# Moving the S5 output work of a two-layer encoder trunk from its attention stage into its key stage

## The chip, the cores and the metric

The kernel runs on the 8 cores of one Trainium2 chip. Every core gets the whole sequence it may see and computes 128 of the 1024 output rows; no core talks to another. The metric is the device time of the slowest core in microseconds (us). In a core, TensorE (PE, with its weight loads as PEld), VectorE (DVE), ScalarE (ACT), GpSimd (POOL) and SyncE (SP, which here only issues DMAs) run their own instruction streams in order and meet at semaphores.

## What is computed

One even and one odd residual layer over 16 learned meta rows and 1024 frames of width 1024. The change lies in the even layer:

```python
def _even_layer(h, ...):
    z = _rmsnorm(h, norm_g) @ w_in
    q, k, v, g_sb, u, g_ssm = split(z)
    q = _rmsnorm(q.reshape(bsz, L, SB_HEADS, HEAD_DIM), q_g)
    k = _rmsnorm(k.reshape(bsz, L, SB_HEADS, HEAD_DIM), k_g)
    y_sb = _stick_breaking(q, k, v).reshape(bsz, L, SB_WIDTH) * silu(g_sb)
    y = gelu(_s5_scan(u, log_dt, a_re, a_im, b_re, b_im, c_re, c_im, d_skip))
    y = y * sigmoid(y @ w_glu + b_glu)
    y_ssm = y * silu(g_ssm)
    return concat([y_sb, y_ssm]) @ w_out
```

Stick-breaking attention has 8 heads of 64: for each query row sigmoid(z) times a running product of sigmoid(-z) over the later keys. The odd layer is a windowed attention of 16 heads.

## The kernel before

The program is four stages: input, key, attention, odd. Each is one block, and a block ends with a barrier of all engines, so no engine begins the next stage before the last engine has ended this one. Within a block the order on each engine is the order in which the code is written; PSUM is used as a ring of banks, and PE waits for the bank that it fills to be emptied (`ring.wait_free`: entry n waits for entry n-8, as there are eight banks).

**The key stage** (`key_stage`) makes the values, then keys and queries in 16 units: units 0 to 2 are the first pair of key heads in three column pieces, 3 to 5 the second pair, 6 to 9 the four query tiles (208 columns), 10 to 15 the other keys (352 columns). A unit u goes through all engines:

- PE: `mm` u, 24 matmuls into a bank (L230);
- DVE: `keep(u)` scales it out of the bank (L1035);
- ACT: the squares (L1016), their rounding (L1018), for some units the rounding of a later weight tile (L209), and then the root of the unit before (L1027);
- POOL: the rest of the squares (L932); PE: `ms` u, their mean over a head (L985, L986);
- DVE: `finish(u-1)`, a reciprocal (L1139) and a product (L1141), and then `keep(u+1)`.

The table `order` sets the order on PE and ACT: `mm` u+1 stands ahead of `ms` u. Beside the first units DVE runs the S5 state recurrence; it sets `vc_done` when the states are there. From them PE makes the S5 outputs in four parts, `y` 0 to 3, of 16 accumulations over two or two matmuls each (L966, L969). In the kernel before `y` 0 stands between `mm` 15 and `ms` 15 and `y` 1 to 3 behind `ms` 15.

**The attention stage** (`attention_stage`) takes 12 tiles i of 128 query rows: `score(i)` on PE (L1243), two sigmoids on ACT (L1359, L1362), a scan and a product on DVE (`running`, L1436 and L1444), transposes on PE (`turn`, L1267), their copies on ACT (L1377), and the sums over the values on PE (`weigh`, L1295). A thirteenth small piece is the "edge" (meta keys), scored in one bank for all tiles. Before, this stage also holds the rest of the S5 work: POOL clears the block-diagonal query tiles `q_diagonal` and `q_meta`, DVE copies the queries into them (L1426, L1427), and only then does PE score tile 0; ACT applies the GELU to `y` 1 to 3 (L1161, in the key stage to `y` 0), PE turns the rows (`turn_rows`, L1233), DVE copies them to `yT` (L1432); near the end PE multiplies by `w_glu` (`glu()`, L1318, placed ahead of the last two tiles' transposes), ACT takes the sigmoid (L1393) and DVE applies the gate in two products (L1476, L1478). The rounding of three weight tiles for the odd stage (L209 on ACT, L216 on POOL) runs beside it.

Of the kernel before, what the change touches and what calls it, by code (L numbers as in the profile page):

```python
# [21 lines left out]
ALU = mybir.AluOpType  # L22
ACT = mybir.ActivationFunctionType
# [822 lines left out]
def key_stage(nc, m, a, area):  # L846
# [8 lines left out]
    m.yq = [m.rows[:, TC * P * i:TC * P * (i + 1)].rearrange("p (j n) -> p j n", j=TC) for i in range(2)]  # L855
# [26 lines left out]
    index = plan.index
    m.y_ring, m.y_index, m.y_parts = ring, index, m.sem("y_parts")
# [26 lines left out]
    with nc.Block() as block:  # L910
        @block.sync
        def _(sp):
# [3 lines left out]
            send_tiles(m, sp, NT0)  # L916

        @block.gpsimd
        def _(pool):
# [7 lines left out]
            for u, (kind, p, c) in enumerate(units):  # L927
# [6 lines left out]
                while rested < NT0 and rested in rounded_after(u):  # L934
                    rest_tile(m, pool, rested)
                    rested += 1

        @block.tensor
        def _(pe):
            for key in order:  # L940
# [14 lines left out]
                elif key[0] == "y":  # L955
# [15 lines left out]
                    last.then_inc(ring.filled, 1)  # L971
                elif key[0] == "mm":
# [17 lines left out]
        def _(act):  # L990
# [6 lines left out]
            for key in [k for o in order if o != late for k in ((late, o) if o == ("ms", 1) else (o,))]:  # L997
# [30 lines left out]
            y_rows(m, act, 0)  # L1028

        @block.vector  # L1030
        def _(dve):
# [110 lines left out]

            dve.wait_ge(vc_done, 1)
# [5 lines left out]
            for u in range(first + 1, len(units)):  # L1149
                keep(u)  # L1150
                finish(u - 1)
            finish(len(units) - 1)


def y_rows(m, act, kk):

    n = m.y_index["y", kk]
    m.y_ring.wait_filled(act, n)
    rows = m.yq[kk % 2][0:NYC].rearrange("p j (g e c) -> p e g j c", e=2, c=GC)
    for e, done in enumerate((m.y_parts, m.y_ring.emptied["gelu"])):  # L1160
# [11 lines left out]
def attention_stage(nc, m, a, area):  # L1172
    wglu = area.take("w_glu_sb", 4 * 512).rearrange("p (k n) -> p k n", k=4)
    yT = area.take("yT", 4 * NQ).rearrange("p (k n) -> p k n", k=4)
    sg = area.take("glu", 4 * NQ)
    qd = area.take("q_diagonal", NTL * P).rearrange("p (t n) -> p t n", t=NTL)
    qm = area.take("q_meta", NPAIR * EW).rearrange("p (t n) -> p t n", t=NPAIR)
# [24 lines left out]
    for kk in range(4):  # L1202
        plan.add(("y", kk), "dve")
# [994 lines left out]
```

## Time and profile before

| | |
|---|---|
| three timed runs | 484.27 us median (482.96 to 501.2) |
| the profiled execution | 488.13 us; span of its slowest core 486.4 us (core 7), of the fastest 477.3 us |
| PE busy, share of the span | 405.7 us, 83% |
| DVE | 341.9 us, 70% |
| ACT | 209.9 us, 43% |
| POOL | 68.3 us, 14% |

All rows below are of core 7 in that execution, in microseconds from its span's start; its key stage ends at about 288.0 us and its attention stage at about 363.9 us. Busy time says what an engine did, not what the stage waited for: that is read from the idle time in front of an instruction, which the rows give in brackets with the instruction that ended it. "PEclk" is the share of TensorE's full clock that was granted.

### The profile page before, as it was taken

What the parts mean: (1) busy time and instruction counts of PE and PEld (TensorE: products, weight loads), DVE (VectorE), ACT (ScalarE), POOL (GpSimd) and SP (SyncE); (2) the same over time, 40 slices, a digit from 0 to 9 for tenths busy, and PEclk for the clock granted to TensorE, in tenths of its full rate; (3) what the DMA queues carried; (4) which work ended last, traced back from release to release, by engine and by line L of the source; (5) the groups of instructions that cost most, each with busy time, mean ns of one, the idle gap of its engine ahead of it and who ended that gap; (6) DMA issues with size and microseconds to landing.
All of it is one profiled execution on the core that took longest, in us unless ns stands there. A gap on an engine that the chain in (4) does not pass through costs nothing. (4 is left out here: it accounts for less than half of the span.)

```text
span 486.4 us, 7627 instructions; the slowest of 8 cores (477.3 to 486.4 us)
## 1 busy us (share of the span) xinstructions
PE 405.7 (83%) x3003; PEld 367.7 (76%) x3003; DVE 341.9 (70%) x697; ACT 209.9 (43%) x378; POOL 68.3 (14%) x73
## 2 busy tenths in 40 slices
PE   0898792876979998799699878999988779899777
PEld 0898792776979998799699645566777679889467
DVE  7764778895059999555556744799935998976790
ACT  5743401325640300444432414777533456647720
POOL 1000003300220030137532110111000220000000
PEclk9999897759889999799889997899998778888868
DMA  7984258833036020013200004010008555942021
GB/s 210 327 299 140 88 177 103 199 102 122 1 37 116 35 86 1 1 44 88 88 1 0 1 26 148 0 46 1 2 1 249 211 173 174 291 142 87 1 86 44
DMA packets 16852, 48.06 MB, mean 99 GB/s; under 512 B 5504, under 2 KB 6016, under 8 KB 16672
## 3 DMA queue, kind: packets, MB, share of 16 engines
q1 hardware_dynamic: 15472, 43.24, 28.6%
q0 software_dynamic: 768, 2.16, 3.4%
q10 hardware_dynamic: 576, 2.16, 1.3%
q8 instruction: 24, 0.39, 0.3%
q14 instruction: 12, 0.10, 0.1%
HBM read 43.69 MB, written 2.69 MB: 95 GB/s over the span
## 5 line engine op out<-in xcount | busy, mean ns | idle before, releaser
L230 PE MATMUL wide<-x_hi,w_hi_a 128*128 128x352 f32 (+1 forms) x224 | 75.3, 336 | 30.4 <-DVE w_lo_a L216 30.4
L230 PE MATMUL wide<-x_lo,w_hi_a 128*128 128x352 f32 (+1 forms) x224 | 74.4, 332 | 0.0
L230 PE MATMUL wide<-x_hi,w_lo_a 128*128 128x352 f32 (+1 forms) x224 | 74.1, 331 | 0.0
L230 PEld LDWEIGHTS wide<-x_hi,w_hi_a 128*128 128x128 f32 x224 | 47.7, 213 | 31.3 <-DVE w_lo_a L216 17.8
L1139 DVE RECIPROCAL squares<-squares 128x352 f32<-128x352 f32 (+1 forms) x16 | 34.0, 2127 | 29.6 <-ACT squares L1027 29.6
L209 ACT ACTIVATE w_hi_a<-w_raw_a 128x1024 fp32r<-128x1024 f32 x32 | 33.2, 1048 | 42.1 <-DMA w_raw_a<-w_even 18.6
L230 PEld LDWEIGHTS wide<-x_hi,w_lo_a 128*128 128x128 f32 x224 | 47.8, 214 | 0.0
L230 PEld LDWEIGHTS wide<-x_lo,w_hi_a 128*128 128x128 f32 x224 | 47.8, 213 | 0.0
L216 POOL TENSOR_TENSOR w_lo_a<-w_raw_a,w_hi_a 128x1024 fp32r<-128x1024 f32 x13 | 31.2, 2409 | 70.5 <-ACT w_hi_a L209 70.5
L952 PE MATMUL wide<-w_hi_a,x_hi 128*128 128x256 f32 (+1 forms) x104 | 31.2, 300 | 7.7 <-DVE k_or_s L1035 4.6
L216 DVE TENSOR_TENSOR w_lo_a<-w_raw_a,w_hi_a 128x1024 fp32r<-128x1024 f32 x19 | 23.6, 1243 | 13.9 <-ACT w_hi_a L209 13.8
L952 PE MATMUL wide<-w_lo_a,x_hi 128*128 128x256 f32 (+1 forms) x104 | 31.1, 299 | 0.0
L952 PE MATMUL wide<-w_hi_a,x_lo 128*128 128x256 f32 (+1 forms) x104 | 30.9, 297 | 0.0
L1016 ACT ACTIVATE squares<-k_or_s 128x352 f32<-128x352 f32 x12 | 6.0, 497 | 55.7 <-DVE k_or_s L1035 55.3
L1243 PE MATMUL wide<-k_or_s,q_diagonal 128*128 128x512 f32 (+2 forms) x48 | 26.8, 688 | 3.4 <-DVE q_diagonal L1427 3.4
L952 PEld LDWEIGHTS wide<-w_hi_a,x_hi 128*128 128x128 f32 (+1 forms) x104 | 20.8, 200 | 8.2 <-DVE k_or_s L1035 4.8
L1436 DVE TENSOR_TENSOR_SCAN stick<-stick,zero 128x896 f32<-128x896 f32 (+2 forms) x12 | 25.7, 2144 | 1.2 <-ACT stick L1359 1.2
L216 DVE TENSOR_TENSOR w_lo_b<-w_raw_b,w_hi_b 128x1024 fp32r<-128x1024 f32 x16 | 20.3, 1298 | 5.5 <-ACT w_hi_b L209 5.5
L932 POOL TENSOR_TENSOR squares_lo<-squares,squares_hi 128x352 fp32r<-128x352 f32 (+1 forms) x16 | 13.8, 863 | 65.0 <-ACT squares_hi L1018 61.1
L458 POOL DMA_DIRECT2D v_or_u<-u_reorder x16 | 9.0, 571 | 84.8 <-DMA u_reorder<-uT 71.0
L952 PEld LDWEIGHTS wide<-w_hi_a,x_lo 128*128 128x128 f32 (+1 forms) x104 | 20.9, 201 | 0.0
L1655 PE MATMUL wide<-w_hi_b,split_x 128*128 128x256 f32 (+1 forms) x80 | 18.3, 324 | 3.1 <-DVE w_lo_b L216 3.1
(366 smaller groups left out, 1097.8 us busy)
## 6 DMA issues: line engine op xcount, KB each, us to landing
w_raw_a<-w_even SPq DMA_DIRECT2D x24, 512.0 KB, 4.4
w_raw_b<-w_odd SPq DMA_DIRECT2D x12, 512.0 KB, 4.9
ca<-x_rows SPq DMA_DIRECT2D x8, 512.0 KB, 10.4
w_raw_a<-w_odd SPq DMA_DIRECT2D x6, 512.0 KB, 4.9
w_raw_b<-wo_odd SPq DMA_DIRECT2D x5, 512.0 KB, 4.0
x_ring<-x_cols SPq DMA_DIRECT2D x3, 704.0 KB, 9.5
k_or_s<-x_cols SPq DMA_DIRECT2D x3, 704.0 KB, 12.8
w_raw_a<-wo_even SPq DMA_DIRECT2D x4, 512.0 KB, 8.7
```

Source lines behind the costliest of these rows:

```text
L209: act.activation(m.split[m.split_of[i]][0], m.stage[m.stage_of[i]], ACT.Copy).then_inc(m.w_hi, 1)
L216: eng.tensor_tensor(lo, m.stage[m.stage_of[i]], hi.bitcast(F32), ALU.subtract).then_inc(lo_done(m, i)[0], 1)
L230: ins = nc.tensor.matmul(out, w[:, k], x[:, k, cols], start=(k == 0 and n == 0), stop=(k == KD - 1 and n == 2))
L458: pool.dma_start(m.uj[GC * j:GC * j + GC, 8 * t0:8 * t1, :], u_dram[t0:t1].rearrange("t (g c) j s -> j c (t g) s", c=GC)[j]).then_inc(u_mo ...
L932: pool.tensor_tensor(squares_lo[:, 0:w], squares[u % 2][:, 0:w], squares_hi[u % 2][:, 0:w].bitcast(F32), ALU.subtract).then_inc(sq_split, 1)
L952: last = nc.tensor.matmul(out, x[:, k, cols], w[:, 0:2, k, :], start=(k == 0 and j == 0), stop=(k == KD - 1 and j == 2))
L1016: act.activation(squares[u % 2][:, 0:w], dst, ACT.Square).then_inc(squared, 1)
L1139: dve.reciprocal(r, r).then_inc(inverted, 1)
L1243: nc.tensor.matmul(z[:, c], qd[:, i, :], m.kT[:, i // 3, c], start=True, stop=True, skip_group_check=True)
L1436: return dve.tensor_tensor_scan(back, back, zero.broadcast_to((P, n)), first, ALU.mult, ALU.add)
L1655: last = nc.tensor.matmul(out, x[:, k, c], w[:, :, k, :], start=(first and k == ks[0] and j == 0), stop=(k == KD - 1 and j == 2), skip_gro ...
```

## The change

All of the S5 output work goes into the key stage. In `order`, `y` 0 to 3 stand behind `mm` 3 and ahead of `mm` 4. The transposes ("turn" 0 and 1 behind `ms` 4, 2 behind `ms` 5, 3 behind `ms` 6) and the two halves of the product with `w_glu` ("glu" 0 and 1 behind `ms` 8) become entries of the same ring of eight banks. ACT applies the GELU to `y` 0 and 1 behind unit 3's squares and to `y` 2 and 3 behind the root of unit 4, and takes the gates' sigmoid between units 9 and 10. DVE copies the turned rows behind `finish(4)` (two), `finish(5)` and `finish(6)`, applies the gates behind `finish(10)` and places the queries behind `finish(11)`. POOL clears the query tiles behind unit 4's rest; SP loads `w_glu` behind the stage's last weight tile, into the place of the S5 tables. The attention stage starts with its masks and `score(0)`; its edge's sigmoids stand behind tile 1's and no longer behind tile 0's; `glu()` and its gate leave its end.

```diff
-        else:
-            order.append(("y", 0))
         if i > first:
             order.append(("ms", i - 1))
-    order += [("y", kk) for kk in range(1, 4)]
+        order += {first: [("y", kk) for kk in range(4)], first + 2: [("turn", 0), ("turn", 1)],
+                  first + 3: [("turn", 2)], first + 4: [("turn", 3)], first + 6: [("glu", 0), ("glu", 1)]}.get(i, [])
...
+            ring.wait_filled(sp, index["y", 3])
+            sp.dma_start(wglu, a["w_glu"]).then_inc(glu_loaded, 16)
...
+                if u == first + 1:
+                    ring.wait_filled(pool, index["y", 3])
+                    pool.memset(m.qd, 0.0).then_inc(cleared, 1)
+                    pool.memset(m.qm, 0.0).then_inc(cleared, 1)
...
+                elif key[0] == "turn":
+                    kk = key[1]
+                    ring.wait_free(pe, n)
+                    ring.wait_emptied(pe, index["y", kk])
+                    for j in range(TC):
+                        last = nc.tensor.transpose(ring.bank(n)[:, NYC * j:NYC * j + NYC], yq[kk % 2][0:NYC, j, :],
+                                                   m.ident[0:NYC, 0:NYC])
+                    last.then_inc(ring.filled, 1)
+                elif key[0] == "glu":
+                    pe.wait_ge(glu_loaded, 16)
+                    ring.wait_emptied(pe, index["turn", 3])
+                    ring.wait_free(pe, n)
...
+            y_late = [("y", 2), ("y", 3)]
+            for key in [k for o in order if o != late and o not in y_late
+                        for k in ((late, o) if o == ("ms", 1) else (y_late[0],) if o == ("turn", 0) else
+                                  (y_late[1],) if o == ("turn", 1) else (o,))]:
...
+                    ring.wait_filled(act, index["y", 3] if kk else n)
+                    if kk >= 2:
+                        ring.wait_filled(act, index["turn", kk - 2])
...
+                if u == first + 2:
+                    keep_turned(0)
+                    keep_turned(1)
+                elif u == first + 3:
+                    keep_turned(2)
+                elif u == first + 4:
+                    keep_turned(3)
+                elif u == first + 8:
+                    apply_glu()
+                elif u == first + 9:
+                    place_queries()
...
-            pe.wait_ge(q_placed, 2)
-            pe.wait_ge(masks_ready, 1)
             score(0)
-            for kk in range(4):
-                turn_rows(kk)
             score(1)
-            yring.wait_emptied(pe, yindex["y", 3])
             score_edges()
             for i in range(NTL + 2):
                 if i + 2 < NTL:
                     score(i + 2)
-                elif i + 2 == NTL:
-                    glu()
```

How the instructions stand at three places. First PE in the key stage, from the last matmul of `mm` 5 into `mm` 6; before:

```order
L230 MATMUL wide<-x_hi,w_lo_a 128x352
L985 MATMUL wide<-squares_hi,headmean 128x352 [waits emptied_act_61,sq_split_68]
L986 MATMUL wide<-squares_lo,headmean 128x352
L230 MATMUL wide<-x_hi,w_hi_a 128x208 [waits emptied_act_61,w_lo_pool_3]
L230 MATMUL wide<-x_lo,w_hi_a 128x208
```

and now (L989 are the transposes of `y` 0 and 1):

```order
L230 MATMUL wide<-x_hi,w_lo_a 128x352
L1015 MATMUL wide<-squares_hi,headmean 128x352 [waits emptied_dve_62,sq_split_73]
L1016 MATMUL wide<-squares_lo,headmean 128x352
L989 MATMUL wide<-ident,s_rows 128x26 [waits emptied_gelu_63]
L989 MATMUL wide<-ident,s_rows 128x26 x7
L989 MATMUL wide<-ident,s_rows 128x26 [waits emptied_gelu_63]
L989 MATMUL wide<-ident,s_rows 128x26 x7
L230 MATMUL wide<-x_hi,w_hi_a 128x208 [waits emptied_gelu_63,w_lo_pool_3]
```

The first matmul of `mm` 6 waited for a bank that ACT's own work empties; now its bank is that of `y` 2, which the GELU empties.

Second ACT, from the squares of unit 5 to the root of unit 5; before:

```order
L1016 ACTIVATE squares<-k_or_s 128x352 [waits emptied_dve_62,finished_58]
L1018 ACTIVATE squares_hi<-squares 128x352 [waits squared_57]
L209 ACTIVATE w_hi_a<-w_raw_a 128x1024 [waits w_loaded_4,filled_60]
L1027 ACTIVATE squares<-wide,eps 128x352 [waits filled_60]
L1016 ACTIVATE squares<-qT 128x208 [waits emptied_dve_62,finished_58]
L1018 ACTIVATE squares_hi<-squares 128x208 [waits squared_57]
L209 ACTIVATE w_hi_a<-w_raw_a 128x1024 [waits w_loaded_5,filled_60]
L1027 ACTIVATE squares<-bank,eps 128x352 [waits filled_60]
```

and now (L1069 writes the GELU of `y`, L1060 is the root):

```order
L1060 ACTIVATE squares<-wide,eps 128x352 [waits filled_60]
L1069 ACT_TABLE_LOAD [waits filled_60]
L1069 ACTIVATE s_rows<-wide 26x4x8x16 [waits filled_60]
L1069 ACTIVATE s_rows<-wide 26x4x8x16
L1069 ACTIVATE s_rows<-wide 26x4x8x16 [waits filled_60]
L1069 ACTIVATE s_rows<-wide 26x4x8x16
L1049 ACTIVATE squares<-qT 128x208 [waits emptied_dve_62,finished_58]
L1051 ACTIVATE squares_hi<-squares 128x208 [waits squared_57]
L209 ACTIVATE w_hi_a<-w_raw_a 128x1024 [waits w_loaded_5,filled_60]
L1060 ACT_TABLE_LOAD
L1060 ACTIVATE squares<-wide,eps 128x352 [waits filled_60]
```

Between two roots stand the four GELU halves and two table loads. The same holds at `y` 0 and 1 (a load ahead of them, one ahead of the root of unit 3) and at the gates' sigmoid (ahead of it, and ahead of the root of unit 9).

Third DVE, from `finish(10)` to `keep(13)`; before:

```order
L1139 RECIPROCAL squares<-squares 128x352 [waits emptied_act_61]
L1141 SCALAR_TENSOR_TENSOR k_or_s<-k_or_s,params_sb,squares 128x352 [waits inverted_59]
L1035 TENSOR_TENSOR k_or_s<-wide,inverse_root 128x352 [waits filled_60]
L1139 RECIPROCAL squares<-squares 128x352 [waits emptied_act_61]
L1141 SCALAR_TENSOR_TENSOR k_or_s<-k_or_s,params_sb,squares 128x352 [waits inverted_59]
L1035 TENSOR_TENSOR k_or_s<-wide,inverse_root 128x352 [waits filled_60]
```

and now:

```order
L1191 SCALAR_TENSOR_TENSOR k_or_s<-k_or_s,params_sb,squares 128x352 [waits inverted_59]
L1201 TENSOR_TENSOR x_ring<-x_ring,ca 128x832 [waits emptied_act_61]
L1204 TENSOR_TENSOR mix<-mix,x_ring 128x832 [waits glu_steps_67]
L1085 TENSOR_TENSOR k_or_s<-wide,inverse_root 128x352 [waits filled_60]
L1189 RECIPROCAL squares<-squares 128x352 [waits emptied_act_61]
L1191 SCALAR_TENSOR_TENSOR k_or_s<-k_or_s,params_sb,squares 128x352 [waits inverted_59]
L1211 COPY u_query<-qT 64x4x16 [waits finished_58,cleared_68]
L1212 COPY ca<-qT 64x12x64
L1211 COPY u_query<-qT 64x4x16
L1212 COPY ca<-qT 64x12x64
L1085 TENSOR_TENSOR k_or_s<-wide,inverse_root 128x352 [waits filled_60]
```

The gate's two products and the four copies of the queries stand between a unit's `finish` and the next `keep`.

## Rows read from the trace of the kernel before

**Rows 1.** Windows view: stretch, length, busy PE, PEld, DVE, ACT, POOL, PEclk, DMA, GB/s
```profile
216.50:288.00 71.50, 64.96 (x443) 56.84 (x441) 39.95 (x39) 25.50 (x48) 25.22 (x19) 0.95 0.10 30
228.50:231.33 2.83, 2.83 (x26) 2.66 (x24) 2.79 (x3) 0.00 (x0) 1.93 (x1) 1.00 0.00 0
233.60:238.11 4.51, 4.51 (x26) 4.33 (x25) 3.22 (x3) 1.09 (x4) 2.36 (x1) 0.62 0.22 67
307.30:353.40 46.10, 42.74 (x464) 30.30 (x463) 45.58 (x40) 32.91 (x48) 7.25 (x3) 0.98 0.04 13
```
**Rows 2.** Timeline of DVE at the key stage's end: start, us, what [idle before <-releaser]
```profile
268.76 0.52 DVE L1035 TENSOR_TENSOR k_or_s<-wide,inverse_root 128x352 f32<-128x352 f32 x1
270.87 2.35 DVE L1139 RECIPROCAL squares<-squares 128x352 f32<-128x352 f32 x1 [1.59 <-ACT squares L1027]
...
273.76 0.52 DVE L1035 TENSOR_TENSOR k_or_s<-bank,inverse_root 128x352 f32<-128x352 f32 x1
...
281.15 0.58 DVE L1141 SCALAR_TENSOR_TENSOR k_or_s<-k_or_s,params_sb,squares 128x352 f32<-128x352 f32 x1
```
**Rows 3.** Timeline of ACT: the root of unit 4
```profile
227.87 0.54 ACT L1027 ACTIVATE squares<-wide,eps 128x352 f32<-128x352 f32 x1
```
**Rows 4.** Timeline of ACT: the switch from root to GELU
```profile
277.66 1.28 ACT L1161 ACT_TABLE_LOAD   x1
278.95 1.20 ACT L1161 ACTIVATE s_rows<-wide 26x512 f32<-26x512 f32 x2
```
**Rows 5.** Timeline of PE: first and last group of y 1 to 3 (12 accumulations)
```profile
276.98 0.43 PE L966 MATMUL wide<-ca,s_query 128*58 128x128 f32 x2
...
287.60 0.41 PE L969 MATMUL wide<-x_ring,u_query 128*26 128x128 f32 x4
```
**Rows 6.** Timeline of DVE: keep of units 4, 5, 6 and 10
```profile
220.37 0.53 DVE L1035 TENSOR_TENSOR k_or_s<-wide,inverse_root 128x352 f32<-128x352 f32 x1 [3.29 <-PE wide L230]
...
225.37 0.52 DVE L1035 TENSOR_TENSOR k_or_s<-wide,inverse_root 128x352 f32<-128x352 f32 x1
...
231.33 0.37 DVE L1035 TENSOR_TENSOR qT<-wide,inverse_root 128x208 f32<-128x208 f32 x1
...
249.91 0.52 DVE L1035 TENSOR_TENSOR k_or_s<-wide,inverse_root 128x352 f32<-128x352 f32 x1
```
**Rows 7.** Timeline of PE: ms 6, and the last matmul of mm 10
```profile
233.33 0.36 PE L985 MATMUL wide<-squares_hi,headmean 128*128 128x208 f32 x1 [1.99 <-POOL squares_lo L932]
...
249.24 0.33 PE L230 MATMUL wide<-x_hi,w_lo_a 128*128 128x352 f32 x1
```
**Rows 8.** Groups by line, 288 to 364 us, of steps that move: busy us, mean ns
```profile
L1318 PEld LDWEIGHTS wide<-yT,w_glu_sb 128*128 128x128 f32 x32 | 5.6, 190 | 0.0
...
L1432 DVE COPY yT<-bank 128x208 f32<-128x208 f32 x4 | 2.1, 530 | 5.8 <-PE bank L1233 5.8
...
L1427 DVE COPY q_diagonal<-qT 64x768 f32<-64x768 f32 x2 | 1.1, 547 | 0.0
L1478 DVE TENSOR_TENSOR mix<-mix,glu 128x832 f32<-128x832 f32 x1 | 1.0, 1027 | 0.0
```
**Rows 9.** Timeline of DVE in the attention stage: first instruction, second tile, last tile
```profile
288.37 0.06 DVE L1414 MEMSET zero<- 128x1 f32 x1 [6.64 <-PEq L910]
...
307.30 2.16 DVE L1436 TENSOR_TENSOR_SCAN stick<-stick,zero 128x960 f32<-128x960 f32 x1 [0.32 <-ACT stick L1359]
...
351.68 1.22 DVE L1444 TENSOR_TENSOR weights<-weights,stick 128x1024 f32<-128x1024 f32 x1
```
**Rows 10.** Timeline of PE in the attention stage: edges, two scores, last tile's turn
```profile
301.95 2.90 PE L1250 MATMUL bank<-k_or_s,q_diagonal 128*128 128x32 f32 x24
...
305.37 3.68 PE L1243 MATMUL wide<-k_or_s,q_diagonal 128*128 128x512 f32 x4
...
309.71 1.67 PE L1243 MATMUL wide<-k_or_s,q_diagonal 128*128 128x512 f32 x4
...
358.27 1.09 PE L1267 MATMUL wide<-ident,weights 128*128 128x128 f32 x8
```

More of the change, by code:

```diff
@@ L971, in _ @@
                     last.then_inc(ring.filled, 1)
+                elif key[0] == "turn":
[10 more added lines that the diff above has]
+                    ring.wait_free(pe, n)
+                    for i in range(2):
+                        mt = 2 * key[1] + i
+                        for k in range(4):
+                            last = nc.tensor.matmul(ring.bank(n)[:, NQ * i:NQ * i + NQ], wglu[:, k, P * mt:P * mt + P], yT[:, k, :],
+                                                    start=(k == 0), stop=(k == 3), skip_group_check=True)
+                    last.then_inc(ring.filled, 1)
                 elif key[0] == "mm":
@@ L1027, in _ @@
                     act.activation(root[u % 2][:, 0:w], ring.bank(n)[:, 0:w], ACT.Sqrt, bias=m.eps).then_inc(done, 1)
-            y_rows(m, act, 0)
+                elif key[0] == "y":
+                    kk = key[1]
+                    ring.wait_filled(act, index["y", 3] if kk else n)
+                    if kk >= 2:
+                        ring.wait_filled(act, index["turn", kk - 2])
+                    rows = yq[kk % 2][0:NYC].rearrange("p j (g e c) -> p e g j c", e=2, c=GC)
+                    for e, sem in enumerate((y_parts, ring.emptied["gelu"])):
+                        act.activation(rows[:, e], ring.bank(n)[ODD * e:ODD * e + NYC, :].rearrange(
+                            "p (g j c) -> p g j c", g=4, j=TC), ACT.Gelu_apprx_tanh).then_inc(sem, 1)
+                elif key[0] == "glu":
+                    ring.wait_filled(act, n)
+                    for i in range(2):
+                        mt = 2 * key[1] + i
+                        last = act.activation(sg[:, NQ * mt:NQ * mt + NQ], ring.bank(n)[:, NQ * i:NQ * i + NQ], ACT.Sigmoid,
+                                              bias=m.p["bglu"][:, mt:mt + 1])
+                    last.then_inc(done, 1)
+            act.preload_act_table_set("sigmoid_and_others")
         @block.vector
@@ L1222, in _ @@
         def _(sp_):
-            sp_.dma_start(wglu, a["w_glu"]).then_inc(glu_loaded, 16)
             send_tiles(m, sp_, NT0 + NREADY)
@@ L1345, in _ @@
         def _(act):
-            for kk in range(1, 4):
-                if kk >= 2:
-                    yring.wait_filled(act, yindex["y", kk - 2])
-                y_rows(m, act, kk)
-            act.preload_act_table_set("sigmoid_and_others")
             early = [NT0 + i for i in range(NREADY)]
@@ L1387, in move_edges @@
                 act.activation(eT[0:EW, p, :], turns.bank(n)[0:EW, 0:3 * P], ACT.Copy).then_inc(turns.emptied["act"], 1)
-            def open_gates():
-                act.wait_ge(glu_summed, 1)
-                for mt in range(4):
-                    o = BANK * (mt // 2) + NQ * (mt % 2)
-                    last = act.activation(sg[:, NQ * mt:NQ * mt + NQ], zset[0][:, o:o + NQ], ACT.Sigmoid,
-                                          bias=m.p["bglu"][:, mt:mt + 1])
-                last.then_inc(glu_opened, 1)
             for i in range(NTL + 3):
```

105 lines of the change are left out of this document (40 added, 65 removed).

## The prediction

> **What bounds the kernel now.** The stages end at barriers, so each stage's length counts by itself, and I read them one after the other: first the windows, then the timelines of DVE, ACT and PE at the two ends of the stages that change.
>
> In the key stage no engine is full from unit 4 on; a loop over two engines sets its pace. [rows 2]: `keep(14)` begins at 268.76 and `keep(15)` at 273.76, a period of 5.00 us. In between DVE waits 1.59 us for ACT's root, then works through the reciprocal of 2.35 us and the product, and only then takes the next unit; ACT's root in turn stands behind the squares of the unit that DVE has just kept. PE is ahead of this loop: `keep(5)`, `keep(6)` and `keep(10)` show no wait for a product [rows 6]. Whatever is put into the loop on DVE between `finish` and `keep`, or on ACT between the squares and the root, lengthens it by its whole duration, and nothing later gives it back. Up to unit 4 it is otherwise: there DVE waited 3.29 us for PE's product [rows 6].
>
> The stage's end: DVE ends its last `finish` at 281.73 [rows 2], but PE goes on with `y` 1 to 3 until 288.0 [rows 5]. So 6.3 us of PE work are exposed there.
>
> The attention stage begins at 288.3 and its second tile's scan, from which DVE does not stop, at 307.30 [rows 9]; from there to 353.4 DVE is busy 45.58 of 46.10 us [rows 1]. What the stage can win is thus ahead of 307.3 and behind 352.9, where the last tile's weights are ready [rows 9].
>
> **The change part by part: the key stage.** I follow how late each `keep` is against before.
>
> (1) `y` 0 to 3 stand ahead of `mm` 4. Twelve accumulations took 276.98 to 288.0, 0.92 us each [rows 5]; sixteen take 14.7. `keep(4)` waits for PE, DVE has nothing else to do, and the loop cannot run faster later: +14.7. In return the stage no longer ends with PE's 6.3 us: -6.3.
>
> (2) Table loads. A load takes 1.28 us, and the next activation follows 1.29 after its start [rows 4]. The one ahead of the root of unit 3 stands between squares and root: +1.3, `keep(5)` is 16.0 late, at 241.4. The one ahead of GELU 0 lies under the wait for PE and costs nothing.
>
> (3) Unit 6. `mm` 6 now fills the bank of `y` 2, so it waits until its GELU is over. The root of unit 4 ended 3.04 us behind the start of `keep(5)` [rows 3, 6]; then come a load (1.28) and the two halves of `y` 2 (1.20 [rows 4]): 241.4 + 3.04 + 2.5 = 246.9. PE, done with the transposes by about 241 (32 of them, some 2.6 us for the stage, otherwise in its spare time), has then waited some 5 us. A query product of 24 matmuls took 2.8 us at the full clock (`mm` 7, 228.5 to 231.3), but 4.5 (`mm` 8, 233.6 to 238.1, granted 0.62) [rows 1] behind a wait of 1.99 us [rows 7]; behind the longer wait here I take 4.3. `keep(6)` comes at 251.2, against 231.33 before: 19.9 late. At the full clock 249.7: 18.3. Without this wait DVE would have been ready at 231.3 + 16.0 + two copies of `yT` of 0.53 [rows 8] = 248.4, so these two copies are covered; uncovered they cost 1.1.
>
> (4) A load ahead of the root of unit 5, 1.3, and the copies behind `finish(5)` and `finish(6)`, 0.53 each: +2.4, 22.3 late.
>
> (5) The product with `w_glu` is 5.6 us of PE [rows 8] between `ms` 8 and `mm` 10. `mm` 10 ended at 249.5 [rows 7], and `keep(10)` began at 249.91 [rows 6], so 0.5 us of it is covered: +5.1. If the slow spell that a wait brings (1.7, the difference of `mm` 8 and `mm` 7 in [rows 1]) was in `mm` 10 before and is not now, 3.4. The load of 1 MB of `w_glu` is hidden as long as it lands ahead of `ms` 8; SP issues it behind the last weight tile, some 10 us earlier by my count. If it is later, each us costs one.
>
> (6) The load ahead of the root of unit 9: +1.3. The gate's products behind `finish(10)`, 2 of 1.03 [rows 8]: +2.1. The query copies behind `finish(11)`, 2 of 0.55 [rows 8] and two small ones: +1.3. POOL's clearing of the query tiles lies between two units' rests, in POOL's idle time: nothing; about 1.5 if its next rest had to wait.
>
> Together 14.7 + 1.3 + 3.9 + 2.4 + 5.1 + 4.7 = 32.1 us late at the last `finish`, which so ends at 313.8 where PE ended at 288.0: the key stage is **25.8 us longer**, 22.5 by the lower values of (3) and (5).
>
> A rule weighed at (2), (4) and (6): the load row is followed 1.29 us later by the next activation [rows 4], with no gap. The Trainium skill, "ScalarE: Activation LUTs", section "What ACT_TABLE_LOAD costs", counts a drain of about 1.38 us beside the load, 2.66 us a switch; by it the three exposed switches would add 4.1 us, and the result would be 4.1 us later than below. The row shows no such drain, and I go by the row. The same page's "Table sets: the hidden batching unit" tells to batch activations by set, which speaks against this change: three times it puts another set between two roots.
>
> **The attention stage.** Its head: now the second tile's scan begins 19.0 us behind the stage's start (288.3 to 307.3). In the changed kernel the chain is score 0, score 1, the edges, the edge's two sigmoids (0.5 each) and two small scans. A score took 3.7 us with its mask at half the clock (305.37) and 1.9 at the full one (309.71); the edges 3.4 (301.95 to 305.4) [rows 10]. PE comes out of a wait, so I take the first score slow (3.4) and the second fast: 3.4 + 1.9 + 3.4 + 1.0 + 0.7 = 10.4, **8.6 us gained**; with both slow 12.2, 6.8 gained. GELU, table load, transposes and `yT` copies of before no longer stand in this chain.
>
> Its end: the last tile's weights are ready at 352.9 [rows 9], but PE turns them only at 358.27 [rows 10], as the product with `w_glu` stood ahead of the transposes of the last two tiles. Without it PE turns them at once: **5.4 us gained**. Behind that the order is as before, and DVE's two gate products lay in a wait for PE and give nothing.
>
> **Sum.** 25.8 - 8.6 - 5.4 = **+11.8 us**, between +8.5 and +13.6 by the bounds. The profiled execution would go from a span of 486.4 (488.1 us in all) to 498 (500); its excess over the median of the three runs, 3.9 us, I take as unchanged: 484.3 + 11.8 = **496.1 us**, 2.4% slower. Some 2% is about what a measurement of this kernel can tell from no change.
>
> **The rivals.**
>
> A: the units catch up, and only PE's work counts. It would be so if the distance from `keep` to `keep` fell under 5.0 us after the `y` matmuls, with PE then feeding the loop as fast as it can; it decides from the first unit in which DVE waits for PE again. PE was idle for 6.5 of the 71.5 us from 216.5 to 288.0 [rows 1]; this idle time would take up most of the transposes and of the gate product (8.2 us), PE would end at 289.7 and the last unit 4.7 behind it: the key stage 6.4 longer, the attention stage 14.0 shorter, 476.7 us, not slower. The period of 5.00 us with DVE's wait for ACT inside speaks against it. Chance 0.08.
>
> B: only `y` and the DVE steps cost; the loads find the root waiting anyway, PE never waits for the GELU, and the gate product finds room in PE's spare time. Then the key stage is 14.7 - 6.3 + 5.6 = 14.0 longer: 484.3 us, no change. Against it: the root's input is there before the load ends. Chance 0.15.
>
> C: all moved work is hidden, `y` too: the key stage ends 6.3 earlier, 464 us. That needs a PE wait of 15 us near unit 4, and [rows 6] show the reverse there: DVE waits for PE. Chance 0.05.
>
> D: TensorE's clock. The longer units give PE more and longer waits; behind a wait of 1.99 us it was granted 0.62 of its clock [rows 1, 7]. If each of the last six units lost 1.7 us so and PE became the bound, the kernel would take 10 us more: 506. PE's lead over the loop speaks against it. Chance 0.10.
>
> **How the numbers follow.** The forecast has 0.62; of it a tenth or so falls under the 2% mark (9.7 us; its lower bound is +8.5). Slower by over 2%: 0.62 - 0.08 + 0.10 = 0.64. Within 2%: 0.08 + 0.08 + 0.15 = 0.31. Faster: 0.05. The range goes from between A and B, 479, to between the forecast's upper end (498) and D, 503; the forecast's own range is 492.8 to 497.9.
>
> **What would show it.** In the changed profile: DVE idle some 18 us ahead of `keep(4)`, released by PE; a gap of PE ahead of `mm` 6, released by ACT; a wait of DVE for PE ahead of `keep(10)`; periods of 7 and 6.4 us around `keep(12)` and `keep(13)`; the stage's last `finish` at about 314; the second scan 10 to 12 us behind the attention stage's start; no gap between the last weights and their transposes. Wrong would be the forecast if the `keep` period after unit 4 were shorter than 5 us, or if the attention stage gained far more than 14 us, as by a scan loop that DVE no longer bounds.

## The result, and the profile after

The changed kernel takes 497.00 us, the median of four runs (496.58 to 497.15), beside 483.62 us for the kernel before on the same chip: ratio 1.028, interval 1.026 to 1.030, **13.4 us slower**. 496.1 us had been forecast. One of the four executions of the kernel before, of 501.2 us, fell in a slower state of the chip, and the ratio leaves it out. The profiled execution took 496.58 us; its slowest core is core 1, from which the rows below come.

The stages of each core can be read from DVE's timeline: `keep(3)`, the attention stage's first instruction, its second scan, the last tile's weights, and the odd stage's first product. Medians over the eight cores of the profiled executions, in us:

| | keep(3) to attention stage | to the second scan | to the last weights | to the odd stage | rest |
|---|---|---|---|---|---|
| before | 71.85 | 19.16 | 45.56 | 11.70 | 116.7 |
| after | 97.48 | 10.94 | 45.51 | 6.39 | 114.9 |
| difference | +25.6 | -8.2 | 0.0 | -5.3 | -1.8 |

The price lies in the key stage. DVE's timeline of core 1 there, which answers to [rows 2] and [rows 6]: `keep` of units 4, 5, 6, 10, 11, 12 and 13, and the last `finish`.

```profile
235.26 0.52 DVE L1085 TENSOR_TENSOR k_or_s<-wide,inverse_root 128x352 f32<-128x352 f32 x1 [18.10 <-PE wide L230]
...
241.69 0.52 DVE L1085 TENSOR_TENSOR k_or_s<-bank,inverse_root 128x352 f32<-128x352 f32 x1
...
252.12 0.38 DVE L1085 TENSOR_TENSOR qT<-wide,inverse_root 128x208 f32<-128x208 f32 x1 [3.56 <-PE wide L230]
...
277.63 0.52 DVE L1085 TENSOR_TENSOR k_or_s<-bank,inverse_root 128x352 f32<-128x352 f32 x1 [4.69 <-PE bank L230]
...
282.89 0.52 DVE L1085 TENSOR_TENSOR k_or_s<-wide,inverse_root 128x352 f32<-128x352 f32 x1
...
289.89 0.52 DVE L1085 TENSOR_TENSOR k_or_s<-wide,inverse_root 128x352 f32<-128x352 f32 x1
...
296.26 0.52 DVE L1085 TENSOR_TENSOR k_or_s<-wide,inverse_root 128x352 f32<-128x352 f32 x1
...
313.66 0.59 DVE L1191 SCALAR_TENSOR_TENSOR k_or_s<-k_or_s,params_sb,squares 128x352 f32<-128x352 f32 x1
```

Three waits for PE in brackets are the three places of the forecast: 18.10 us behind the `y` matmuls, 3.56 at `mm` 6, 4.69 behind the product with `w_glu`. Against [rows 6] the first four `keep` shown are 14.9, 16.3, 20.8 and 27.7 us late; against [rows 2] the last `finish` is 32.5 us late.

ACT's timeline, the two switches around `y` 2 and 3 (L1069) and the root of unit 5; it answers to [rows 3] and [rows 4].

```profile
244.18 0.54 ACT L1060 ACTIVATE squares<-wide,eps 128x352 f32<-128x352 f32 x1
244.73 1.28 ACT L1069 ACT_TABLE_LOAD   x1
246.03 2.42 ACT L1069 ACTIVATE s_rows<-wide 26x512 f32<-26x512 f32 x4
...
254.34 1.28 ACT L1060 ACT_TABLE_LOAD   x1
255.64 0.55 ACT L1060 ACTIVATE squares<-wide,eps 128x352 f32<-128x352 f32 x1
```

The next activation follows 1.30 us behind a load's start. The same moment on PE, the first matmul of `mm` 6 (before, it ran without a wait on ACT's GELU):

```profile
247.37 0.51 PE L230 MATMUL wide<-x_hi,w_hi_a 128*128 128x208 f32 x1 [6.58 <-ACT s_rows L1069]
```

Windows of core 1 (columns as in [rows 1], which they answer to): the stage from `keep(3)` on, `mm` 6, the scan loop.

```profile
216.60:314.30 97.70, 76.63 (x506) 67.94 (x506) 44.95 (x49) 38.56 (x64) 26.47 (x21) 0.87 0.10 33
...
247.40:252.10 4.70, 4.70 (x26) 4.70 (x26) 1.16 (x3) 1.02 (x2) 0.00 (x0) 0.60 0.36 115
325.20:370.70 45.50, 40.98 (x494) 28.82 (x491) 45.02 (x40) 33.38 (x49) 8.39 (x3) 1.00 0.04 13
```

PE was busy 76.6 of 97.7 us in the stage at 0.87 of its clock, where it had been 65.0 of 71.5 at 0.95; `mm` 6 ran at 0.60. The scan loop is as long as before and DVE is still busy in nearly all of it.

The attention stage's ends, PE's timeline (first score, edges, last tile's transposes) and DVE's (second scan, last product), for [rows 9] and [rows 10]:

```profile
314.57 3.32 PE L1295 MATMUL wide<-k_or_s,ca 128*128 128x512 f32 x4 [4.64 <-PEq L916]
...
320.30 2.84 PE L1304 MATMUL bank<-k_or_s,ca 128*128 128x32 f32 x24
...
370.72 1.09 PE L1321 MATMUL wide<-ident,weights 128*128 128x128 f32 x8
```

```profile
325.19 2.13 DVE L1447 TENSOR_TENSOR_SCAN stick<-stick,zero 128x960 f32<-128x960 f32 x1
...
369.41 1.22 DVE L1455 TENSOR_TENSOR weights<-weights,stick 128x1024 f32<-128x1024 f32 x1
```

The first score begins with the stage; the second scan stands 10.6 us behind it (18.9 before), and the transposes follow the last weights by 0.09 us (5.4 before).

### The profile page after: what moved, and what is told of

It reads as the page before. It is cut to its first block and busy times, and to the rows that moved or that the text cites. A ratio compares the mean times of both kernels' runs of the same rounds, so it can differ in the third digit from the quotient of the medians.

```text
span 494.8 us, 7636 instructions; the slowest of 8 cores (487.2 to 494.8 us)
## 1 busy us (share of the span) xinstructions
PE 399.2 (81%) x3003; PEld 362.1 (73%) x3003; DVE 340.0 (69%) x697; ACT 217.1 (44%) x383; POOL 69.2 (14%) x73
## 5 line engine op out<-in xcount | busy, mean ns | idle before, releaser
L230 PE MATMUL wide<-x_hi,w_hi_a 128*128 128x352 f32 (+1 forms) x216 | 73.7, 341 | 37.6 <-DVE w_lo_a L216 31.0
L230 PE MATMUL wide<-x_lo,w_hi_a 128*128 128x352 f32 (+1 forms) x216 | 72.1, 334 | 0.0
L230 PE MATMUL wide<-x_hi,w_lo_a 128*128 128x352 f32 (+1 forms) x216 | 72.0, 334 | 0.0
L209 ACT ACTIVATE w_hi_a<-w_raw_a 128x1024 fp32r<-128x1024 f32 x32 | 33.2, 1047 | 42.3 <-DMA w_raw_a<-w_even 18.9
L230 PEld LDWEIGHTS wide<-x_hi,w_lo_a 128*128 128x128 f32 x216 | 46.7, 216 | 0.0
L216 POOL TENSOR_TENSOR w_lo_a<-w_raw_a,w_hi_a 128x1024 fp32r<-128x1024 f32 x13 | 32.2, 2485 | 66.5 <-ACT w_hi_a L209 66.5
L1295 PE MATMUL wide<-k_or_s,ca 128*128 128x512 f32 (+2 forms) x48 | 24.4, 638 | 4.6 <-PEq L916 4.6
L230 PE MATMUL bank<-x_hi,w_hi_a 128*128 128x352 f32 (+1 forms) x72 | 22.9, 318 | 0.0
L230 PE MATMUL bank<-x_lo,w_hi_a 128*128 128x352 f32 (+1 forms) x72 | 22.4, 311 | 0.0
L230 PE MATMUL bank<-x_hi,w_lo_a 128*128 128x352 f32 (+1 forms) x72 | 22.4, 311 | 0.0
```

The lines of the kernel that those rows point to most:

```text
L209: act.activation(m.split[m.split_of[i]][0], m.stage[m.stage_of[i]], ACT.Copy).then_inc(m.w_hi, 1)
L216: eng.tensor_tensor(lo, m.stage[m.stage_of[i]], hi.bitcast(F32), ALU.subtract).then_inc(lo_done(m, i)[0], 1)
L230: ins = nc.tensor.matmul(out, w[:, k], x[:, k, cols], start=(k == 0 and n == 0), stop=(k == KD - 1 and n == 2))
L1295: nc.tensor.matmul(z[:, c], qd[:, i, :], m.kT[:, i // 3, c], start=True, stop=True, skip_group_check=True)
```

## The experiments

The theory: behind unit 4 the loop has one speed, and what is put ahead of a `keep` is paid there and never made good, while the gain at the attention stage's two ends did not need it. First come four kernels that take one cost out of the changed kernel, then one that takes the tail's cost out of the kernel before, then kernels that keep the gain and not the price. The runs were made on several chips, so each is compared with the kernel before on its own chip, and differences of ratios are taken at 485 us. Such a difference from the changed kernel is uncertain by 1.5 to 2 us; what is smaller is read from the stages.

**One of four matmuls in each accumulation of y** (y_quarter), in the changed kernel.

```diff
-                        for r in range(2):
-                            nc.tensor.matmul(ring.bank(n)[0:ODD + NYC, cols], vc[r][:, g2, :], m.ca[:, r, g2, 1:TC + 1],
-                                             start=(r == 0), stop=False, skip_group_check=True)
-                        for e in range(2):
...
+                        last = nc.tensor.matmul(ring.bank(n)[0:ODD + NYC, cols], vc[0][:, g2, :], m.ca[:, 0, g2, 1:TC + 1],
+                                                start=True, stop=True, skip_group_check=True)
```

> The changed kernel with one of the four matmuls of each accumulation of y 0 to 3 (it leaves out three quarters of the S5 outputs' sum), so that 11.0 of the 14.7 us of PE ahead of unit 4 go. Theory (the loop from unit 4 on cannot run faster, so what stands ahead of keep(4) is paid in full): keep(4) comes 11.0 us earlier, every later keep too, and the kernel takes 486.0 us. Rival A (the units would catch up behind the y matmuls, PE's sum alone counts): the loop then already makes good a part of the 11.0 us; the last finish moves by less than 7 us, 490 us or more. A third view (the loop waits for the weight tiles or their rounding, not for PE): under 4 us, 493 us or more.

Measured: 485.30 us, ratio 1.0005 (0.998 to 1.003), 13.4 us less than the changed kernel. DVE's timeline of core 4, `keep` 3 to 6:

```profile
218.48 0.53 DVE L1081 TENSOR_TENSOR k_or_s<-wide,inverse_root 128x352 f32<-128x352 f32 x1 [1.03 <-PE wide L230]
226.18 0.53 DVE L1081 TENSOR_TENSOR k_or_s<-wide,inverse_root 128x352 f32<-128x352 f32 x1 [7.17 <-PE wide L230]
232.61 0.52 DVE L1081 TENSOR_TENSOR k_or_s<-bank,inverse_root 128x352 f32<-128x352 f32 x1
243.47 0.38 DVE L1081 TENSOR_TENSOR qT<-wide,inverse_root 128x208 f32<-128x208 f32 x1 [4.00 <-PE wide L230]
```

`keep(4)` comes 7.70 us behind `keep(3)`, not 18.63: 10.9 us less; the key stage's median falls from 97.48 to 86.49, 11.0 us. Nothing was made good on the way. Rival A and the view of the weight tiles fall. (The ratio gives 2.4 us more: the second scan comes 1.3 us sooner behind its stage's start, and the rest is within the interval of 1.5.)

**A copy in place of the GELU** (gelu_as_copy).

```diff
-                            "p (g j c) -> p g j c", g=4, j=TC), ACT.Gelu_apprx_tanh).then_inc(sem, 1)
+                            "p (g j c) -> p g j c", g=4, j=TC), ACT.Copy).then_inc(sem, 1)
```

> The changed kernel with a plain copy in place of the GELU (it leaves the GELU out), so that three table loads go which the theory counts as exposed: ahead of the root of unit 3, ahead of y 2 (through the wait of mm 6) and ahead of the root of unit 5; the one ahead of y 0 is hidden. Theory (each costs its own 1.3 us): 3 x 1.3 = 3.9 us less, 493.1 us. If a switch cost the load and a drain of 1.38 us beside it: 8.0 us less, 489 us. Rival B (the root's input comes later than the load ends, loads are hidden): no change, 497 us.

Measured: 497.34 us, ratio 1.025 (1.022 to 1.028): 1.6 us less, not 3.9; with an uncertainty of 1.8 us that is not told apart from nothing, but 3.9 and 8.0 are ruled out. The period from `keep(4)` to `keep(5)` falls from 6.43 to 5.15 us on every core: 1.28, one load. The Trainium skill, "ScalarE: Activation LUTs", section "What ACT_TABLE_LOAD costs", counts a drain of about 1.38 us beside each load; this difference has no room for it, so the measurement decides for the load alone. But on five of the eight cores what the loads had given is gone again by `keep(10)`. The first matmul of `mm` 6 on core 4 (in the changed kernel it waits 6.58 us), then windows of cores 4 and 1 over the same 20.4 us from `mm` 6 on:

```profile
246.86 0.51 PE L230 MATMUL wide<-x_hi,w_hi_a 128*128 128x208 f32 x1 [3.87 <-ACT s_rows L1069]
```

```profile
246.70:267.10 20.40, 20.24 (x98) 19.60 (x99) 9.97 (x13) 5.97 (x13) 6.91 (x5) 0.50 0.31 104
...
243.30:263.70 20.40, 17.66 (x125) 16.78 (x126) 10.65 (x14) 7.81 (x15) 8.81 (x7) 0.83 0.32 104
```

On core 4 PE is granted half its clock for the whole stretch, although it is busy 20.24 of 20.40 us; on core 1 it is back at the full clock within 7 us and does a quarter more matmuls (125 records against 98). The same windows give 0.50 on five cores and 0.83 on three. DVE's timeline of core 4, `keep` 6 to 8:

```profile
252.32 0.37 DVE L1085 TENSOR_TENSOR qT<-wide,inverse_root 128x208 f32<-128x208 f32 x1 [2.85 <-PE wide L230]
...
259.30 0.38 DVE L1085 TENSOR_TENSOR qT<-bank,inverse_root 128x208 f32<-128x208 f32 x1 [0.76 <-PE bank L230]
...
266.09 0.38 DVE L1085 TENSOR_TENSOR qT<-wide,inverse_root 128x208 f32<-128x208 f32 x1 [1.47 <-PE wide L230]
```

So DVE waits for PE at `keep(7)` and `keep(8)`, where in the changed kernel it does not. Key stage: 97.3 to 97.5 us on the five cores with the long slow stretch, 95.2 to 95.4 on the three others. On these three `keep(9)` stands 3.3 us nearer to `keep(3)` than in the changed kernel (49.5 us for a median of 52.8), not far from the 3.9 of the theory, and the wait for PE behind the product with `w_glu` then takes 1.2 of them back. The loads cost about what the theory says, yet taking them away gives less, since the units then wait for PE; on the five cores its clock makes it so, which is rival D in small. Rival B (the loads are hidden) is refuted by the period of `keep(5)`.

**Four row buffers** (four_rows): GELU of all four parts in one go, under DVE's wait for `mm` 4.

```diff
+    yq += [ca[:, 4 * NQ + NTL * P + TC * P * i:4 * NQ + NTL * P + TC * P * (i + 1)].rearrange("p (j n) -> p j n", j=TC)
+           for i in range(2)]
...
-            y_late = [("y", 2), ("y", 3)]
...
-                    if kk >= 2:
-                        ring.wait_filled(act, index["turn", kk - 2])
```

> The changed kernel with four row buffers for y instead of two, and the GELUs of y 2 and 3 straight behind those of y 0 and 1, under DVE's wait for mm 4; nothing is left out. mm 6 then finds its bank empty. Theory (mm 6 waits for the GELU of y 2, and the load ahead of the root of unit 5 is exposed): the wait of 6.58 us ahead of mm 6 and DVE's 3.56 us ahead of keep(6) go, the two copies of yT are now exposed, and one load of 1.3 us less stands ahead of a root: 4.7 us less, 492.3 us. Rival (PE makes good the wait later, or the loop has a slack of its own behind unit 6): under 1.5 us, 495.5 us or more.

Measured: 492.65 us, ratio 1.016 (1.013 to 1.019), 5.8 us less; the key stage 5.6 us shorter (91.87). Core 7, `keep` 5 and 6:

```profile
243.55 0.52 DVE L1082 TENSOR_TENSOR k_or_s<-bank,inverse_root 128x352 f32<-128x352 f32 x1
250.28 0.37 DVE L1082 TENSOR_TENSOR qT<-wide,inverse_root 128x208 f32<-128x208 f32 x1
```

No wait at `keep(6)`, a period of 6.73 us and not 10.43. The theory holds. By the stages' medians 5.2 us are gained up to `keep(7)`, where 4.7 were forecast, and 0.4 more at `keep(10)`; where this surplus comes from is not shown. (PE's clock does not explain it by these rows: on core 7 it is 1.00 from 243 to 250 us, with `mm` 6, but 0.66 from 250 to 260.)

**A quarter of the gate's product** (gate_quarter), in the changed kernel:

```diff
-                        for k in range(4):
-                            last = nc.tensor.matmul(ring.bank(n)[:, NQ * i:NQ * i + NQ], wglu[:, k, P * mt:P * mt + P], yT[:, k, :],
-                                                    start=(k == 0), stop=(k == 3), skip_group_check=True)
+                        last = nc.tensor.matmul(ring.bank(n)[:, NQ * i:NQ * i + NQ], wglu[:, 0, P * mt:P * mt + P], yT[:, 0, :],
+                                                start=True, stop=True, skip_group_check=True)
```

> The changed kernel with one of the four steps of the product with w_glu (it leaves out three quarters of the gate's sum): 4.2 of 5.6 us of PE go ahead of mm 10. Theory (PE's lead over the loop covers 0.5 us of the 5.6 only): DVE's wait of 4.69 us ahead of keep(10) falls to some 0.5, the kernel takes 4.2 us less, 492.8 us. Rival B (the product finds room in PE's spare time, and the wait at keep(10) is made good by the key units behind it): no change, 497 us.

Measured: 493.98 us, ratio 1.018 (1.015 to 1.021), 4.9 us less; the key stage 3.9 shorter (93.58), where 4.2 were forecast. Core 0, `keep(10)`, first in the changed kernel and then here:

```profile
275.36 0.53 DVE L1085 TENSOR_TENSOR k_or_s<-bank,inverse_root 128x352 f32<-128x352 f32 x1 [3.73 <-PE bank L230]
```

```profile
274.11 0.53 DVE L1084 TENSOR_TENSOR k_or_s<-bank,inverse_root 128x352 f32<-128x352 f32 x1 [0.43 <-PE bank L230]
```

3.73 us have become 0.43; over the eight cores waits of 3.7 to 5.4 us have become 0 to 1.1. Rival B falls here too.

**The same cut in the kernel before** (before_gate_quarter), in `glu()` near the attention stage's end, the same edit.

> The kernel before with one of the four steps of its product with w_glu near the attention stage's end (it leaves out three quarters of the gate's sum). Theory (the 5.6 us of this product stand between the last weights and their transposes, 5.4 us of gap, and nothing behind covers them): the gap falls to some 1.2 us, 4.2 us less than before, ratio 0.991. Rival (behind the gap another wait comes last, so the end gains nothing): ratio 1.000.

Measured: 481.73 us, ratio 0.994 (0.991 to 0.997). From the last weights to the odd stage 7.47 us, not 11.70: 4.2 less, as the theory says. The whole kernel gained 3.0 (1.7 to 4.3, so 4.2 is not excluded).

**The queries placed in the key stage's tail, the S5 work left at its end** (queries_in_tail), in the kernel before:

```diff
             finish(len(units) - 1)
+            dve.wait_ge(cleared, 2)
+            dve.wait_ge(finished, len(units))
+            for h in range(2):
...
-            y_rows(m, act, 0)
+            for kk in range(3):
+                y_rows(m, act, kk)
...
-            pe.wait_ge(q_placed, 2)
             score(0)
-            for kk in range(4):
-                turn_rows(kk)
...
+                if i == 0:
+                    turn_rows(0)
+                    turn_rows(1)
```

The loop over `h` holds the copies into `q_meta` and `q_diagonal`, which now lie where `x_hi` was; `y` 3 has its GELU first thing in the attention stage.

> The kernel before with y 0 to 3 left where they were, behind the key units; only what stood ahead of the first score is moved: the query tiles are cleared and filled and the GELU of y 0 to 2 runs while PE makes y 1 to 3, masks and score 0 come first in the attention stage, PE turns the rows of y behind score 2 and ACT copies them, the edge's sigmoids stand behind tile 1's. The product with w_glu stays near the end. Nothing is left out. Theory (the changed kernel's gain at the stage's head needed no S5 output, only the queries; the price of 26 us in the key stage came from the S5 work): the key stage ends where it did, the second scan comes about 10.5 us behind the stage's start and not 18.9, 8 us less than before, ratio 0.983. Rival (the transposes and copies of the rows, now beside the scan loop, hold up PE or ACT by their 2.6 and 2.4 us and more): ratio 0.992 to 1.000.

Measured: 477.26 us, ratio **0.986** (0.981 to 0.992), 1.4% less than the kernel before. The stages' medians, in the order of the table: 71.82, 8.22, 47.97, 13.01. PE's timeline of core 6 (first score, third score, the rows' transposes) and DVE's (second scan, fourth scan):

```profile
289.75 1.74 PE L1265 MATMUL wide<-k_or_s,x_hi_again 128*128 128x512 f32 x4 [0.34 <-PEq L925]
...
296.44 3.51 PE L1265 MATMUL wide<-k_or_s,x_hi_again 128*128 128x512 f32 x4
...
300.54 1.15 PE L1255 MATMUL wide<-ident,x_hi_again 26*128 26x26 f32 x16
```

```profile
297.97 2.13 DVE L1456 TENSOR_TENSOR_SCAN stick<-stick,zero 128x960 f32<-128x960 f32 x1
...
308.33 2.02 DVE L1456 TENSOR_TENSOR_SCAN stick<-stick,zero 128x896 f32<-128x896 f32 x1 [2.80 <-ACT stick L1379]
```

The key stage ends where it did. PE goes from `y` 3 into the first score with a gap of only 0.34 us and does it in 1.74 us, where the changed kernel took 3.32; so the head wins 10.9 us, more than the changed kernel's. The fourth scan then waits 2.80 us: ahead of its score stand the rows' transposes and copies, and also a slow third score (3.51 us for 1.98 in the changed kernel), and these rows don't separate the shares. The scan loop is 2.4 longer, and the end 1.3, for which no run here shows a cause. In sum -7.2 by the stages. The theory holds, with a share for its rival.

**The edges later** (edges_late) and **the gate's product spread** (gate_spread), each on top of the one before.

```diff
             for i in range(NTL):
                 running(i)
+                if i == 0:
+                    continue
+                if i == 1:
...
```

> The kernel queries_in_tail with the edge scans of tile 0 behind tile 1's scan on DVE, so that DVE no longer waits for the edge's scores between its first two tiles. Theory (score 0, score 1, the edges and their sigmoids stand on the path to the second scan): the second scan begins 7.5 us behind the stage's start and not 10.5, 3 us less than queries_in_tail, ratio 0.977. Rival (PE's score of tile 2, or ACT, then holds the third scan back): under 1 us, ratio 0.982.

```diff
+    GLU_AT = {4: 0, 5: 1, 7: 2, 8: 3}
...
-                elif i + 2 == NTL:
-                    glu()
+                if i in GLU_AT:
+                    glu(GLU_AT[i])
```

> The kernel edges_late with the product with w_glu in four parts of 1.4 us behind the sums of tiles 4, 5, 7 and 8, each emptied by ACT's sigmoid, and not in one piece ahead of the last two tiles' transposes. Theory (PE has 3.4 us of spare time in the scan loop, and the product's 5.6 us at the end are exposed): 5.4 us gained at the end, 2 to 3 lost in the loop, 3 us less than edges_late, ratio 0.971. Rival (PE falls behind the scan loop and the loop waits for scores): 0 to 2 us more than edges_late.

Measured: 477.56 us, ratio 0.986 (0.982 to 0.990), and 480.03 us, 0.989 (0.983 to 0.995). Both rivals are right. With the edges later the second scan comes 1.6 us earlier (6.58), and the loop takes 1.65 more (49.62). With the product spread the end is 5.3 us shorter (7.75) and the loop 6.7 longer (56.35). Core 4 of gate_spread, the ninth tile's score and the quarter of the product ahead of it on PE, its first sigmoid on ACT and its scan on DVE (L1271 is the mask that ends a score):

```profile
328.16 1.65 PE L1344 MATMUL wide<-x_hi_again 128*128 128x208 f32 x8 [0.52 <-ACT weights_turned L1399]
329.64 1.88 PE L1268 MATMUL wide<-k_or_s,x_hi_again 128*128 128x512 f32 x4
```

```profile
331.58 1.02 ACT L1381 ACTIVATE stick<-wide 128x1024 f32<-128x1024 f32 x1 [1.31 <-PE wide L1271]
```

```profile
332.64 2.29 DVE L1456 TENSOR_TENSOR_SCAN stick<-stick,zero 128x1024 f32<-128x1024 f32 x1 [2.40 <-ACT stick L1381]
```

PE was busy 42.7 of 46.1 us of this loop [rows 1], and a piece of 1.65 us finds no room in it: the score comes late, the sigmoid behind it, the scan behind that, and the loop grows by more than the 5.6 us moved.

**Parts of y in PE's spare time** (y_in_query_units, y_one_a_unit), in queries_in_tail:

```diff
+        order += [("part", *g) for g in {7: [(0, 0), (0, 1)], 8: [(0, 2), (0, 3)], 9: [(1, 0), (1, 1)], 10: [(1, 2), (1, 3)]}.get(i, [])]
...
-    ring = m.ring(m.banks, plan)
+    ring = m.ring(m.banks[0:6], plan)
```

> The kernel queries_in_tail with y 0 and y 1 cut into their eight groups of 0.92 us, two behind each of ms 6 to ms 9, into two banks of their own (the key stage's ring has six instead of eight); y 2 stands where y 0 stood, y 3 behind ms 15. Nothing is left out. Theory (PE has room beside the loop in the query units: a period of 4.8 to 5.5 us against 3.5 us of PE work): of 7.4 us moved some 1.5 lengthen the loop, the last finish comes 1.5 us later than in queries_in_tail, the query copies of 1.3 us behind it are no longer covered, and the key stage ends 3.5 us earlier: ratio 0.979. Rival (what is put on PE there is paid in full, as ahead of unit 4): the last finish comes 7.4 us later, the stage ends 2.4 us later than in queries_in_tail: ratio 0.991.

> As y_in_query_units, but one group behind each of ms 6 to ms 13. Theory (in a key unit PE needs 4.8 of the loop's 5.0 us, so a group of 0.92 there costs some 0.7, in a query unit nothing): the last finish comes 2.8 us later than in queries_in_tail, the stage ends 2.2 us earlier, ratio 0.982. Rival (PE's lead over the loop takes the groups in the key units too): the stage ends 5 us earlier, ratio 0.976.

Measured: 483.60 us, ratio 0.995 (0.993 to 0.997), and 482.73 us, 0.993 (0.991 to 0.996): both forecasts missed. From `keep(3)` to the attention stage they take 70.34 and 69.16 us, 1.5 and 2.7 less than queries_in_tail. In y_in_query_units `keep(15)` also stands 3.4 us farther behind `keep(3)`, where 1.5 were expected: two groups behind one `ms` are more than PE's spare time there. With one group it is 1.6, where 2.8 were expected. The larger loss is elsewhere: `keep(3)` itself begins at 222.6 and 222.0 us (medians) and not at 215.5. If the ring of six is too short for the values ahead of it, more banks there bring this back.

**Eight banks up to unit 2** (y_eight_groups: one group behind each of `ms` 6 to 13; y_four_groups: only `y` 0, behind `ms` 6 to 9, with seven banks from unit 3 on):

```diff
+    of = [n % 8 if n < wide_until else (n - wide_until + 4 - 2 * EARLY) % (8 - EARLY) for n in range(len(plan.by))]
+    ring.bank = lambda n: m.banks[of[n]]
```

> As y_one_a_unit, but with all eight banks in the ring up to unit 2 and six from unit 3 on. In y_one_a_unit unit 3 began 5.7 us later than in queries_in_tail, before any group of y was moved. Theory (the ring of six held up the values there, not y): keep(3) is back at its old place, the last finish 1.7 us later than in queries_in_tail, the key stage ends 2.7 us earlier, the attention stage's second scan comes 1.7 us later behind its start, as in y_one_a_unit: 1 us less than queries_in_tail, ratio 0.984. Rival (the loss sits elsewhere): as y_one_a_unit, 0.993.

> As queries_in_tail, with y 0 alone cut into its four groups of 0.92 us behind ms 6 to ms 9 (a ring of eight banks up to unit 2, of seven from unit 3 on). In y_one_a_unit the periods up to keep(10) were those of queries_in_tail. Theory (these 3.7 us lie in PE's spare time in the query units, the key units keep their 5.0 us): the last finish comes where it came, PE ends y 3 some 3.7 us earlier, still behind DVE's query copies: 3.5 us less than queries_in_tail, ratio 0.979. Rival (PE's lead over the key units is used up and the loop pays): 0 to 1 us less, 0.985.

Measured: 475.24 us, ratio 0.979 (0.976 to 0.982), and 475.15 us, ratio **0.979** (0.976 to 0.983): 10 us under the kernel before. `keep(3)` is back at 216.0 and 216.3. DVE's timeline, first y_eight_groups (core 4, `keep` 11 and 12), then y_four_groups (core 1, `keep` 11 and 12):

```profile
258.21 0.52 DVE L1082 TENSOR_TENSOR k_or_s<-wide,inverse_root 128x352 f32<-128x352 f32 x1 [1.22 <-PE wide L230]
263.49 0.52 DVE L1082 TENSOR_TENSOR k_or_s<-wide,inverse_root 128x352 f32<-128x352 f32 x1 [0.18 <-PE wide L230]
```

```profile
255.44 0.53 DVE L1082 TENSOR_TENSOR k_or_s<-wide,inverse_root 128x352 f32<-128x352 f32 x1 [0.47 <-PE wide L230]
260.46 0.52 DVE L1082 TENSOR_TENSOR k_or_s<-wide,inverse_root 128x352 f32<-128x352 f32 x1
```

With eight groups PE is the bound from `keep(11)` on, at 5.25 to 5.30 us a unit; with four, DVE waits once, 0.47 us, and is back at 5.0. The key stage takes 69.89 and 68.72 us: 1.9 and 3.1 less than queries_in_tail, where 2.7 and 3.5 were expected. For y_eight_groups a second scan 1.7 us later was expected too; it came at 8.22, unchanged, and the scan loop was 1.5 shorter, so its ratio was lower than forecast for another reason than given. The two kernels take the same time: with eight groups the key stage is 1.2 us longer than with four and the scan loop 1.5 shorter (46.44 and 47.91).

## Why the prediction came out as it did

- **(1) y ahead of mm 4.** +14.7 forecast, +14.9 at `keep(4)`; with three quarters of it taken out, 11.0 of 11.0 came back. The 6.3 us at the stage's end are gone as well: the stage ends 0.3 us behind DVE.
- **(2), (4), (6) loads.** `keep(5)` is 16.3 late (16.0 forecast); one load shortens the period by 1.28 us when it goes. The size was right. What failed is the thought behind it that each load is then worth its 1.3 us in the kernel's time: three gave 1.6 us together, not told apart from nothing, since PE became what the units waited for. (The prediction's 4.1 us for a drain beside each load count three exposed switches; with the one inside (3) they are four, 5.5 us.)
- **(3) unit 6.** `keep(6)` at 252.1 against 251.2. The period ahead of it grew by 4.5 us where 3.9 were forecast: this step was too small by 0.6. PE's wait for the GELU was 6.58 us where some 5 were forecast (the prediction's own 241 and 246.9 make 5.9), and `mm` 6 ran slow, as taken.
- **(5) the gate's product.** +5.1 forecast; on core 1 `keep(9)` is 22.9 late and `keep(10)` 27.7: +4.8. Over the eight cores it is +3.8 to +5.5, and +4.3 in the median: a little too large. gate_quarter confirms the step. (Its cover was read as 0.5 us; the rows give 0.3.)
- **(6) behind unit 9.** The periods to `keep(11)`, `keep(12)` and `keep(13)` are 5.26, 7.00 and 6.37 us, before 3.84, 5.00 and 5.01: +4.8 where 4.7 were forecast.
- **The key stage**: +25.8 forecast, +25.6 by the medians, +26.2 from core 7 before to core 1 after.
- **The attention stage**: head -8.6 forecast, -8.2 by the medians (the first score slow, the second 2.7 us where 1.9 were taken); end -5.4, measured -5.3.
- **The sum.** The stages give +12.1 where 11.8 were forecast; the timed runs give 13.4 (12.5 to 14.7 by the interval). The last 1.3 us are not settled, and that 496.1 lies within 1 us of the measured 497.0 is in part luck: (3) was too small, (5) too large. The rest behind the attention stage differs from core to core by up to 9 us in the kernel before (113.2 to 121.8), and the profiled execution before, the basis of the forecast, had one of the slow ends: from it to the profiled execution after there are only 8.5 us. The forecast took that execution's excess over the median as unchanged; it was 3.9 us before and is -0.4 after.
- **A sign named too simply.** A `keep` period under 5 us behind unit 4 was to show the forecast wrong. There are such periods, 4.78 us from `keep(8)` to `keep(9)`, but the kernel before has 4.79 there: nothing was made good.
- **The rivals.** A is refuted by y_quarter, B by gate_quarter and the period of `keep(5)`, C by `keep(4)`. D has a true core: half-clock stretches do come with PE's waits (0.60 in `mm` 6, 0.87 over the stage), but the loop over DVE and ACT set the pace in all but three units.

## What to carry to other kernels

Ask which part of a moved block the gain needs. Here the earlier start of the scores needed only the queries, 1.3 us of DVE under a tail in which DVE had nothing to do; the S5 work that came along made nearly all of the 25.6 us, in a loop without slack. Work that must go somewhere is best cut into pieces smaller than the spare time of one round of the loop: four groups of 0.92 us, one to a query unit, put the last unit off by some 0.5 us; eight, two to a unit, by 3.4. And a bank taken from a shared ring can be paid for far from where it is used.

## What the runs showed of the hardware

A stretch at half of TensorE's clock can last much longer than the wait ahead of it: in gelu_as_copy, behind a wait of 3.87 us, core 4 was granted 0.50 for 20.4 us in which it was busy 20.2 us, while core 1, behind the same wait, was back at the full clock within 7 us (0.83 in the mean of the same window). What decides between the two these runs don't show; it made 2 us of difference in the key stage. And the first score of the attention stage takes 1.74 us when PE comes straight from matmuls at the full clock and 3.32 us behind a wait of 4.64.
